# Norms of the past tokens from squares of the transposed tiles, with row tiles and query weights loaded in turns

**Trace summary.** How to read it: one execution, slowest core, us unless ns; L and a number is a source line. 1 busy time by engine, 2 the same in 40 slices (tenths; PEclk the granted TensorE clock), 3 DMA queues, 4 the chain that set the end, 5 groups by cost and what they waited for, 6 DMA issues and landing times.

```text
span 252.9 us, 4828 instructions; the slowest of 8 cores (251.4 to 252.9 us)
## 1 busy us (share of the span) xinstructions
PE 240.6 (95%) x1891; PEld 220.5 (87%) x1891; DVE 157.5 (62%) x363; ACT 135.4 (54%) x292; POOL 7.9 (3%) x35
## 2 busy tenths in 40 slices
PE   6896999999999899999999999999999999999991
PEld 6674769999998799899899999999999999999980
DVE  0546874969679994613443877776756666565652
ACT  4545976776798546213144554645444534544454
POOL 2030010000000020001000000000000000000000
PEclk9999999999999999999999999999999999999997
DMA  6999999989117741006999999999999999980002
GB/s 117 295 310 312 335 291 315 319 273 262 66 38 216 239 169 49 0 0 186 248 315 343 316 297 333 343 323 351 325 321 296 317 338 345 334 314 21 3 0 83
DMA packets 18254, 59.18 MB, mean 234 GB/s; under 512 B 2292, under 2 KB 3956, under 8 KB 18232
## 3 DMA queue, kind: packets, MB, share of 16 engines
q1 hardware_dynamic: 17432, 57.15, 70.9%
q0 software_dynamic: 368, 1.32, 1.9%
q10 hardware_dynamic: 432, 0.40, 0.5%
HBM read 58.34 MB, written 0.52 MB: 233 GB/s over the span
## 4 chain that ended last, share of the span: by engine, by line
PE 74%; DVE 8%; ACT 5%; DMA 5%; SPq 4%; issue 2%; DVEq 0%; ACTq 0%
PE ps L1482 31%; PE ps L1147 8%; PE ps L1491 7%; PE ps L1434 6%; DMA raw<-in_x_prior_t 5%; PE ps L1494 4%; PE ps L1139 2%; PE ps L1187 2%; PE ps L1140 2%; PE ps L1141 2%; PE ps L1421 1%; DVE kc L859 1%; DVE qk L869 1%; SPq L382 1%; SPq L401 1%
## 5 line engine op out<-in xcount | busy, mean ns | idle before, releaser
L1482 PEld LDWEIGHTS ps<-h,raw 128*128 128x128 f32 x480 | 55.9, 190 | 1.3
L1482 PE MATMUL ps<-h,raw 128*128 128x130 f32 x480 | 56.1, 274 | 0.0
L1147 PE MATMUL ps<-xo,raw 128*128 128x130 f32 (+2 forms) x288 | 37.5, 289 | 0.0
L1147 PEld LDWEIGHTS ps<-xo,raw 128*128 128x128 f32 x288 | 35.5, 191 | 1.3 <-issue 0.4
L1103 DVE TENSOR_TENSOR down_lo<-raw,down_hi 128x1024 fp32r<-128x1024 f32 x15 | 18.4, 1226 | 9.8 <-ACT down_hi L725 9.8
L1109 DVE SCALAR_TENSOR_TENSOR u_lift<-ps,vec,u_lift 128x128 f32<-128x128 f32 x42 | 14.7, 350 | 10.4 <-ACT u_lift L733 9.7
L733 ACT ACTIVATE u_lift<-ps,vec 128x128 f32<-128x128 f32 x21 | 9.6, 456 | 20.5 <-PE ps L1482 20.5
L1139 PE MATMUL ps<-kp_hi,xt_hi 128*128 128x256 f32 x56 | 16.6, 296 | 1.2 <-DVE kp_lo L989 0.6
L739 ACT ACTIVATE act_hi<-act_f 128x128 fp32r<-128x128 f32 x22 | 6.8, 310 | 20.2 <-DVE act_f L1117 20.2
L1482 PE MATMUL ps<-h,raw_rows 128*128 128x130 f32 x144 | 17.1, 275 | 0.0
L1482 PEld LDWEIGHTS ps<-h,raw_rows 128*128 128x128 f32 x144 | 16.7, 190 | 0.2
(11 more groups left out here) (287 smaller groups left out, 434.0 us busy)
## 6 DMA issues: line engine op xcount, KB each, us to landing
raw<-in_w_blocks SPq DMA_DIRECT2D x54, 512.0 KB, 17.9
raw<-in_w_down SPq DMA_DIRECT2D x15, 512.0 KB, 19.5
raw_rows<-in_w_blocks SPq DMA_DIRECT2D x10, 512.0 KB, 19.3
raw<-in_x_rows SPq DMA_DIRECT2D x7, 512.0 KB, 15.8
raw_rows<-in_w_down SPq DMA_DIRECT2D x7, 512.0 KB, 19.3
raw<-in_x_prior_t SPq DMA_DIRECT2D x6, 448.0 KB, 11.9
raw_x<-in_w_blocks SPq DMA_DIRECT2D x4, 512.0 KB, 19.1
raw<-in_w_key SPq DMA_DIRECT2D x8, 128.0 KB, 8.3
```

Of the source, the lines that this page charges most:

```text
L1147: ins = mm(dst, w_part(b, k), xo[:, k, first:], start=k == 0, stop=k == NK - 1)
L1482: ins = mm(up_bank(i, j)[:, 0:E], w_part(b, k), moving[:, k, :], start=k == 0, stop=k == NK - 1)
```

**Starting point.**

| what | value |
|---|---|
| time, median of 3 runs | 254.67 us (254.26 to 254.92) |
| time of the profiled execution | 254.71 us |
| its span, slowest of 8 cores | 252.9 us (251.4 to 252.9) |
| PE busy | 240.6 us (95%) |
| PEld busy | 220.5 us (87%) |
| DVE busy | 157.5 us (62%) |
| ACT busy | 135.4 us (54%) |
| POOL busy | 7.9 us (3%) |
| DMA | 59.18 MB, mean 234 GB/s |
| chain that ended last | PE 74%, DVE 8%, ACT 5%, DMA 5%, SPq 4% |

**Task.**

```python
def rmsnorm(x, g):
    y = x32 * lax.rsqrt(jnp.mean(x32 * x32, axis=-1, keepdims=True) + EPS)
    return y * g

h = rmsnorm(x, norm1_g)
z = h @ w_in + b_in                # split into aq, ak, av, mq, mk, mv, mo, mi, mf
# sliding-window attention of aq, ak, av; chunkwise mLSTM of the rest:
# its state takes keys (mk, after a causal convolution and SiLU), gates (mi, mf)
# and values (mv) of all earlier tokens
x = x + mix(z) @ w_out
u = causal_dwconv(rmsnorm(x, norm2_g) @ w_up, w_conv, b_conv)
x = x + (silu(gate) * up) @ w_down
return rmsnorm(x, final_g)         # x is 1024 tokens x 1024 features, FFN 2816
```

**Patch.** The squares of the past tokens are taken from the transposed tiles `xp` as they arrive: ScalarE squares each tile of 896 columns, and GpSimd adds the squares of all eight into one tile. Seven products with a column of ones sum it over the partitions, 128 tokens each, into PSUM, and ScalarE takes the root from there. The squares of the row tiles are dropped. The first products of the own tokens now begin once the first four feature tiles of `xo` are made. In the list of loads, row tiles alternate with query weights instead of all coming before them, and the small constants are loaded after the last `xp` tile. The own sum of squares is multiplied after past tile 5 instead of 4, and the low parts and the reciprocal of the own norm change places on VectorE.

```diff
--- before.py
+++ after.py
@@ -74,8 +74,10 @@
 
 LOADS = [("xp", 0), ("w", 0), ("xp", 1), ("w", 1), ("xp", 2), ("xp", 3), ("xo", 0),
          ("xp", 4), ("xo", 1), ("xp", 5), ("xp", 6), ("xp", 7)]
-LOADS += [("xt", i) for i in range(PT)]
-LOADS += [("w", b) for b in range(MQ, UP)]
+for _i in range(PT):
+    LOADS += [("w", MQ + _i), ("xt", _i - 1)] if _i else [("w", MQ)]
+LOADS += [("w", MQ + PT), ("xt", PT - 1)]
+LOADS += [("w", b) for b in range(MQ + PT + 1, UP)]
 
 
 VALUE_ORDER = (0, 2, 1, 3)
@@ -165,10 +167,11 @@
         zk, kc = at(K_AT, "zk", [2, PR + 4]), at(K_AT + 2 * (PR + 4) * 4, "kc", [2, PR])
 
         xg = at(K_AT + 2 * (PR + 4) * 4, "xg", [NK, E])
+        squares_of = at(K_AT + 2 * (PR + 4) * 4, "squares_of", [2, PR])
         rstd_past = kc[:, 1, :]
         kp = at(K_AT, "kp", [PT, 2 * P])
         mt = at(K_AT + 2 * (PR + 4) * 4, "mt", [NK, 2 * P])
-        junk = at(ROWS_AT, "junk", [D])
+        square_sum = at(ROWS_AT, "square_sum", [PR])
         rows_at = [ROWS_AT + ROW_BYTES]
 
         def after_junk(name, shape):
@@ -218,7 +221,7 @@
         eps, unused = sb("eps", [P, 1]), sb("unused", [1, 1])
         one = sb("one", [P, 1])
         zeros4 = sb("zeros4", [ML_HEADS, E])
-        ssq, root, rstd = sb("ssq", [P, PT]), sb("root", [P, PT]), sb("rstd", [P, PT])
+        root, rstd = sb("root", [P, PT]), sb("rstd", [P, PT])
         small = sb("small", [ML_HEADS, 4])
         a_row = sb("a_row", [ML_HEADS, E])
         own_rows = sb("own_rows", [ML_HEADS, 3, E])
@@ -249,6 +252,7 @@
         past_turn = (bank[5][:, 0:P], bank[5][:, P:P + 96])
         past_sums = bank[5][:, W:W + 32].rearrange("p (h i) -> p h i", h=ML_HEADS)
         past_tops, past_shift = bank[5][0:ML_HEADS, 320:320 + P], bank[5][:, 480:480 + ML_HEADS]
+        past_squares = bank[7][:, W:W + PT]
         past_norms = (bank[7], bank[1])
         n_psum = bank[3][:, HALF - 2:HALF]
         head_rows = bank[6][0:ML_HEADS, 2 * E:3 * E]
@@ -276,7 +280,7 @@
         names = """g1_loaded vec_loaded const_loaded hi_made lo_made past_w_made gates_read past_on_pe past_on_dve pre_made
             xt_hi_made xt_made kp_hi_made kp_made
             act_hi_made act_lo_made down_hi_made down_lo_made gate_w_loaded gain_loaded res_loaded mem_made
-            log_room_made y_stored own_squared own_added own_summed own_rooted x_squared x_rooted x_rstd rstd_turned rstd_kept xo_made gates_done block_done z_made k_kept k_scaled k_folded k_conv k_made
+            log_room_made y_stored own_squared own_added own_summed own_rooted x_squared x_added x_summed x_rooted x_rstd rstd_turned rstd_kept xo_made gates_done block_done z_made k_kept k_scaled k_folded k_conv k_made
             zc_masked qk_tap0
             k_turned k_weighed act_step dve_step pool_step own_gates_kept gate_logs
             gate_rows gate_exps gate_turned gate_kept own_spread spread_kept qk_conv qk_made av_turned av_kept
@@ -385,6 +389,7 @@
                     old, m = LOADS[RAW_LAST[n]]
                     if old == "xp":
                         sp.wait_ge(s["lo_made"], SPLITS.index((old, m)) + 1)
+                        sp.wait_ge(s["x_squared"], m + 1)
                         sp.wait_ge(s["gates_read"], m + 1)
                     else:
                         done = {"xt": "xt_made", "xo": "xo_made", "w": "block_done", "down": "down_lo_made"}[old]
@@ -401,7 +406,7 @@
                     sp.dma_start(dst[:, c], x_prior_t[k][:, c]).then_inc(raw_loaded[slot], 16)
                     if k == 1:
                         sp.dma_start(gate_w[:, :, :], w_gate).then_inc(s["gate_w_loaded"], 16)
-                    if k == 3:
+                    if k == NK - 1:
                         sp.dma_start(ident[:, :], ident_in).then_inc(s["const_loaded"], 16)
                         sp.dma_start(rows[:, :], rows4).then_inc(s["const_loaded"], 16)
                         sp.dma_start(keys_off[:, :], key_mask).then_inc(s["const_loaded"], 16)
@@ -434,6 +439,13 @@
             pool.wait_ge(s["mem_made"], 8)
             for h in range(ML_HEADS):
                 nc.gpsimd.memset(head_sel[:, h, h:h + 1], 1.0).then_inc(s["mem_made"], 1)
+
+            for k in range(1, NK):
+                pool.wait_ge(s["x_squared"], k + 1)
+                if k > 1:
+                    pool.wait_ge(s["x_added"], k - 1)
+                nc.gpsimd.tensor_tensor(square_sum[:, :], square_sum[:, :], squares_of[:, k % 2, :], ALU.add)\
+                    .then_inc(s["x_added"], 1)
 
             pool.wait_ge(s["vec_loaded"], 16)
             taps = [column("w_qk", 4 * j, 2) for j in range(ML_TAPS)]
@@ -507,6 +519,7 @@
 
                 act.wait_ge(s["gates_read"], NK)
                 act.wait_ge(s["x_rstd"], 1)
+                wait_raw(act, ("xt", i))
                 nc.scalar.activation(xt_hi[:, i, :], raw_of(("xt", i))[:, :], ACT.Copy, scale=rstd[:, i:i + 1])\
                     .then_inc(s["xt_hi_made"], 1)
 
@@ -516,21 +529,12 @@
                 nc.scalar.activation(xo[:, 4 * k:4 * k + 4, :].rearrange("p k t -> p (k t)"), raw_of(("xo", k))[:, :],
                                      ACT.Square).then_inc(s["own_squared"], 1)
 
-            squares = [0]
-
-            def x_square(i):
-
-                wait_raw(act, ("xt", i))
-                src = raw_of(("xt", i))[:, :]
-                if squares[0]:
-                    act.wait_ge(s["x_squared"], squares[0])
-                squares[0] += 1
-                nc.scalar.activation(junk[:, :], src, ACT.Square, accum_out=ssq[:, i:i + 1]).then_inc(s["x_squared"], 1)
-
-            def x_root():
-                act.wait_ge(s["x_squared"], squares[0])
-                nc.scalar.activation(root[:, :], ssq[:, :], ACT.Sqrt, bias=eps[:, :], scale=1.0 / D)\
-                    .then_inc(s["x_rooted"], 1)
+            def x_square(k):
+
+                if k > 2:
+                    act.wait_ge(s["x_added"], k - 2)
+                dst = squares_of[:, k % 2, :] if k else square_sum[:, :]
+                nc.scalar.activation(dst, raw_of(("xp", k))[:, 0:PR], ACT.Square).then_inc(s["x_squared"], 1)
 
             act.wait_ge(s["mem_made"], 1)
             load_table(ACT.Copy)
@@ -542,22 +546,31 @@
             high("wk", 1)
             high("head", 1)
             high("xp", 1)
-
+            x_square(0)
             high("wk", 2)
             high("xp", 2)
+            x_square(1)
             high("wk", 3)
             high("xp", 3)
+            x_square(2)
             act.wait_ge(s["mem_made"], 12)
             own_square(0)
             high("wk", 4)
             high("xp", 4)
+            x_square(3)
             own_square(1)
             high("wk", 5)
             high("xp", 5)
+            x_square(4)
+            high("wk", 6)
+            high("xp", 6)
             act.wait_ge(s["own_summed"], 1)
             nc.scalar.activation(own_root, bank[7][:, 0:W], ACT.Sqrt, bias=eps[:, :], scale=1.0 / D).then_inc(s["own_rooted"], 1)
-            for item in SPLITS[14:]:
-                high(*item)
+            x_square(5)
+            high("wk", 7)
+            high("xp", 7)
+            x_square(6)
+            x_square(7)
             act.wait_ge(s["vec_loaded"], 16)
             def z_keep(b):
 
@@ -572,9 +585,8 @@
                     ins = nc.scalar.activation(z, z_psum(b)[:, lo:hi], ACT.Identity, bias=column("b_in", b))
                 ins.then_inc(s["z_made"], 1)
 
-            for i in range(PT):
-                x_square(i)
-            x_root()
+            act.wait_ge(s["x_summed"], 1)
+            nc.scalar.activation(root[:, :], past_squares, ACT.Sqrt, bias=eps[:, :], scale=1.0 / D).then_inc(s["x_rooted"], 1)
 
             act.wait_ge(s["gates_done"], 1)
             z_keep(MK)
@@ -797,13 +809,13 @@
             after(nc.vector.tensor_tensor(xo[:, 0:4, :], xo[:, 0:4, :], xo[:, 4:8, :], ALU.add))
             after(nc.vector.tensor_tensor(xo[:, 0:2, :], xo[:, 0:2, :], xo[:, 2:4, :], ALU.add))
             nc.vector.tensor_tensor(xo[:, 0, :], xo[:, 0, :], xo[:, 1, :], ALU.add).then_inc(s["own_added"], 1)
-            for item in SPLITS[12:14]:
+            for item in SPLITS[12:16]:
                 low(*item)
             dve.wait_ge(s["own_rooted"], 1)
             after(nc.vector.reciprocal(own_root, own_root))
+            for item in SPLITS[16:]:
+                low(*item)
             for k in range(2):
-                low("wk", 6 + k)
-                low("xp", 6 + k)
                 for n in range(4 * k, 4 * k + 4):
                     ins = nc.vector.scalar_tensor_tensor(out=xo[:, n, :], in0=raw_of(("xo", k))[:, n % 4 * W:(n % 4 + 1) * W],
                                                          scalar=column("g1", n), in1=own_root, op0=ALU.mult, op1=ALU.mult)
@@ -1195,13 +1207,23 @@
                         ins = mm(bank[4][32 * q:32 * q + 32, 0:n], past_w[:, g, :], raw_of(("xp", g))[:, q * W:q * W + n],
                                  start=g == 0, stop=g == NK - 1)
                     ins.then_inc(s["gates_read"], 1)
```

(18 more changed lines are left out.)

**Effect.** The kernel now needs 11.9% more time.

The changed kernel takes 285.45 us (median of 4 runs, 284.44 to 285.66) against 254.79 us for the kernel before on the same chip. The ratio is 1.1188, 95% interval 1.1136 to 1.1239: 12% slower.

A forecast was written before the change was run, and what follows sets the result against it. TensorE was taken to set the pace after the first loads. The last add near 36.4 us, a 0.4 us wait and 0.9 us of products, less small credits, start the projections 1.0 us late: 255.6 us, range 254.3 to 257.0.

The forecast's parts named there:

- a late sum of squares: Ahead of the own projections: the past tokens' sum of squares comes late, so the projections start 1.0 us late.
- The path that the forecast added up: Last square near 33.3 us, last GpSimd add near 36.4 us, TensorE wait 0.4 us, seven products 0.9 us, then the projections.
- Squares of row tiles off ScalarE free idle time: ScalarE behind the last high part: dropping 7 x 1.24 us of squares frees only idle time, as TensorE reads the result later.
- The last high part moves to about 30.4 us and the low parts are less in the way, so the key tiles end near 34 us: First stage: last high part moves from 28.43 to about 30.4 us; later constants may win 0.4 us; key tiles end near 34 us.
- An add of 0.9 to 2.3 us, likely 1.9: GpSimd: estimated time of one add of 896 columns with two operands, from 520 columns without an operand in 0.53 us.
- TensorE waits 0.4 us for the last add: Before the seven small products: GpSimd's last add ends near 36.4 us and TensorE waits about 0.4 us for it.
- the second path: The adds' cost through their own result: last add near 36.4 us, TensorE waiting about 0.4 us for it.
- Seven products at 0.9 us: TensorE ahead of the projections: seven small products with full weight loads take 0.9 us, by the 0.98 us of seven transposes.
- The strongest way to the other side: Earlier query weights and later constants end the first stage over 1 us earlier, adds hide behind the gate products: 253.8 us.

**Why the prediction was wrong, though its direction was right.**

The forecast was 255.6 us (254.3 to 257.0), slower by 1.0 us through a late sum of squares. It is slower, but by 30.7 us, and for another reason. The path that the forecast added up exists: with the adds cut to two columns the kernel was 0.4% slower than before, about what was forecast. That this agrees is partly luck, as its terms were off in both directions and cancelled. It is a small part of the 30.7 us.

**Main cause.** GpSimd's seven adds of 896 columns hold up VectorE's operations with two operands in SBUF: a low part of the key weights went from 0.42 to 2.30 us, the last low part of the input from 1.15 to 2.99 us. TensorE then waited 2.21 us at past tile 5 and 1.77 us at tile 7 in the core that lost least. With the adds cut to two columns and all else kept, the kernel took 255.0 us against 253.7 us before. With the adds put alone into the kernel before, for nothing, it took 261.64 us.

**Two sizes of it.** The stalls, short stretches at half clock behind them and the seven products moved the start of the own projections from 34.94 to 43.27 us in the median over the cores. Cores with no long low clock ended at 260.75 us in the median, where the cores before end at about 252. The other cores lost about 22 us more: from about 46 to 200 us their granted TensorE clock was about 0.81 instead of 1.00. In every execution two to six cores fell so, and the slowest core sets the time. The adds on GpSimd are not needed for it, a late VectorE is enough: with one delay of 2.2 us on VectorE at tile 7 in the kernel before, and no adds on GpSimd, the time was 280.22 us and 30 of 48 cores fell, against 16 of 88 of the kernel before on that chip. In the changed kernel, the adds of tiles 5 to 7 alone at full width made cores fall in eight of eight executions (280.89 us), those of tiles 1 to 4 alone in three of six.

Point by point:

- *Squares of row tiles off ScalarE free idle time.* Right. With the adds cut to two columns the root of the past norms started at 36.63 us instead of 39.37, and TensorE's transposes of its result at 41.44 us, no earlier than the 41.25 of before.
- *The last high part moves to about 30.4 us and the low parts are less in the way, so the key tiles end near 34 us.* This step failed. The low parts were taken at their old durations beside the adds; the trace before had no add of full width in it, and nothing bounded what the two engines do to each other. In the core that lost least the last high part started at 31.95 us, and the last key term at 37.19 us, behind a low part of 2.99 us. With adds of two columns the last high part started at 29.24 us and the gate products 0.8 us earlier than before in the median, so the new order itself brought more than the 0.4 us counted for it.
- *An add of 0.9 to 2.3 us, likely 1.9.* It measured 2.42 us in the mean on the slowest core, over the range, and 2.26 us on the core that lost least. The Trainium skill's 4497 ns for 2,048 columns (GPSIMD Engine Reference, on reconciling with measured numbers), an estimate of 1.97 us for 896, is likewise low: the shortest add here took 2.08 us, and three in a row beside VectorE's work took 7.29 us.
- *TensorE waits 0.4 us for the last add.* It did not wait for it: the last add ended at 39.11 us, the gate products at 40.1 us. The adds cost through VectorE, not through their own result. The sum counted only the second path.
- *Seven products at 0.9 us.* They took 1.72 us: each runs as two instructions, so there are 14 full weight loads, of 191 ns each, overlapping.
- *No term for the clock.* The page before showed nines in the line of the granted clock up to the last slice, and the sum took it as given. That term was about 22 of the 30.7 us (median span of the cores that fell, 282.4 us, less that of the others, 260.75 us). Both directions of the range assumed that a microsecond lost at 35 us costs one at the end.
- *The strongest way to the other side* had the adds hidden behind the gate products. Most of its early gain of over 1 us exists with adds of two columns (0.8 us in the median, 1.38 us between the slowest cores), but the seven products take it back: that kernel was 0.4% slower than before.

**What stays open.** What brings the long low clock. A pause and restart of the loads alone did not: with the adds cut to two columns and the loads paused, 6 of 56 cores fell, against 16 of 88 of the kernel before on that chip, but TensorE was also less busy behind the pause (13.27 of 16 us). And products of ones in the two stalls did not help (282.92 us, cores low in five of six executions), so idle time of TensorE is not the whole of it. The adds put alone into the kernel before, with a last stall of 1.83 us at tile 6 instead of 7, made cores fall in only one of five. The changed kernel itself was timed on one chip, where one of four executions of the kernel before was slow too. A kernel that keeps the stall but spreads the work behind it was not tried.

**What to carry to other kernels.**

Work given to a free GpSimd is not free while VectorE is on the path: ask which VectorE operations with two operands in SBUF run beside it, and count up to a whole GpSimd instruction as the delay of each one that it meets (here up to 1.9 us, beside adds of 2.1 to 2.8 us). Where such a delay ends in a stall of TensorE just ahead of a long dense stretch on all cores, look at the granted clock of every core, over several executions, before trusting a sum of durations: here one stall of 2.24 us ended in a time 25 us longer (280.22 against 255.19 us).

**What the runs showed of the hardware that was not expected.**

- GpSimd and VectorE held each other up by whole instructions: a VectorE subtraction of 256 columns with two SBUF operands took 2.30 us instead of 0.42 us beside a GpSimd add, and a VectorE operation with one SBUF operand (1.75 us) was untouched. It goes both ways: a GpSimd add of two columns takes 0.20 us alone; in the kernel before with only the seven adds put in, one that started at 33.50 us took 1.04 us, and the VectorE low part beside it ended at 34.49 us.
- A granted clock of about 0.81, between the half clock and the full one, held for some 150 us with TensorE busy throughout. It fell on the cores in pairs (0 and 1, 2 and 3, 4 and 5, 6 and 7), often on one pair of a die and not on the other, with both cores of a pair always low together.
- How often cores of the kernel before fell differed between the three chips of the experiments: 2 of 104, 16 of 88 and 2 of 88 cores.
